# Conv feed-forward of a two-block model: low parts moved from VectorE to GpSimd, and the norm's scale applied to the up half

### Which function is being tuned?

```python
def _rmsnorm(x, g):
    xf = x.astype(jnp.float32)
    y = xf * lax.rsqrt(jnp.mean(xf * xf, axis=-1, keepdims=True) + EPS)
    return (y * g.astype(jnp.float32)).astype(x.dtype)

def _conv_ffn(x, norm_g, w_up, conv_w, conv_b, w_down):
    h = _rmsnorm(x, norm_g)
    up = h @ w_up
    gate, val = up[..., :D_FF], up[..., D_FF:]
    gate = lax.conv_general_dilated(gate, conv_w[:, None, :].astype(gate.dtype), window_strides=(1,),
                                    padding='SAME', dimension_numbers=('NWC', 'WIO', 'NWC'),
                                    feature_group_count=D_FF) + conv_b
    return (jax.nn.silu(gate) * val) @ w_down
...
        x = x + _conv_ffn(x, ffn_norm[layer], ffn_w_up[layer], ffn_conv_w[layer], ffn_conv_b[layer],
                          ffn_w_down[layer])
```

### Which lines change?

It is made of four parts, all in the conv stages:

- the third piece of a weight block of the conv stages (`p == 2`) gets its low part from GpSimd, no longer from VectorE;
- the low part of each hidden tile is made by GpSimd, no longer by VectorE;
- the up half leaves PSUM through VectorE, multiplied by the norm's scale; before, ScalarE copied it unscaled;
- the down result is added to the residual in one VectorE operation; before, it was multiplied by the scale in one and added in a second.

```diff
         def on_pool(bi, p):
-            return p == 2 and blocks[bi][0][0][0][0] not in ("rkv0", "rkv1", "rkv2", "cu0", "cd0", "cu1", "cd1")
+            return p == 2 and blocks[bi][0][0][0][0] not in ("rkv0", "rkv1", "rkv2")
...
         class Hidden:
-            def __init__(self, key, T, lows=None):
-                self.name, self.lows = key, lows or po
+            def __init__(self, key, T):
+                self.name = key
                 self.h, self.l = hidden(key, T)
 
             def ready(self, k):
-                return self.lows["hidden", self.name, k]
+                return po["hidden", self.name, k]
...
-            H = Hidden(stage, T, dv)
+            H = Hidden(stage, T)
...
             def conv_act(w, e):
...
-                        w.wait_ge(dv[stage, "gate", f], *([dv["hidden", stage, f - 2]] if f > 1 else []))
+                        w.wait_ge(dv[stage, "gate", f], *([po["hidden", stage, f - 2]] if f > 1 else []))
                         e.activation(cv[s], gp[s][:, 0:256], ACT.Identity, scale=par(f"cw{n_}0")[:, f:f + 1]).then_inc(*ac.on(stage, "tap", f))
                     else:
-                        w.wait_ge(pe[up, n])
-                        e.activation(ub[s], PS[:, psum[up, n], 0:T], ACT.Copy).then_inc(*ac.on(stage, "up", f))
-                        psum.gone[up, n] = [ac.now()]
                         w.wait_ge(dv[stage, "convolved", f])
...
             def conv_dve(w, e):
...
-                def hidden_dve(f):
-                    w.wait_ge(ac["hidden", stage, f])
-                    e.tensor_tensor(H.l[:, f, :], cv[f % 2], f32(H.h[:, f, :]), SUB).then_inc(*dv.on("hidden", stage, f))
...
-                    if f:
-                        hidden_dve(f - 1)
                     w.wait_ge(ac[stage, "tap", f])
...
                         *dv.on(stage, "convolved", f))
+                    w.wait_ge(pe[up, n])
+                    e.tensor_tensor(ub[s], PS[:, psum[up, n], 0:T], scale, MUL).then_inc(*dv.on())
+                    psum.gone[up, n] = [dv.now()]
                 finish(21)
-                hidden_dve(21)
                 for n, i in enumerate(tiles[dn]):
                     split_low(w, e, i)
                     w.wait_ge(pe[dn, n])
-                    e.tensor_tensor(ub[n % 2], PS[:, psum[dn, n], 0:T], scale, MUL).then_inc(*dv.on())
+                    e.tensor_tensor(X2[:, n, :], X2[:, n, :], PS[:, psum[dn, n], 0:T], ADD).then_inc(*dv.on(*(("n_odd", "input", n) if n_ == 0 else ())))
                     psum.gone[dn, n] = [dv.now()]
-                    w.wait_ge(dv.now())
-                    e.tensor_tensor(X2[:, n, :], X2[:, n, :], ub[n % 2], ADD).then_inc(*dv.on(*(("n_odd", "input", n) if n_ == 0 else ())))
...
             def conv_pool(w, e):
-                for i in (*tiles[up], *tiles[dn]):
+                for n, i in enumerate(tiles[up]):
+                    split_low_pool(w, e, i)
+                    if n % 2 == 0 and n:
+                        f = n // 2 - 1
+                        hidden_pool(w, e, H, f, cv[f % 2], dv[stage, "product", f])
+                hidden_pool(w, e, H, 21, cv[1], dv[stage, "product", 21])
+                for i in tiles[dn]:
                     split_low_pool(w, e, i)
                 po.mark(stage)
```

### What did one profiled run look like?

One profiled execution on the slowest core, in us unless ns is written; L12 is line 12 of the kernel. 1 busy time (PEld: TensorE's weight loads), 2 busy tenths in 40 slices (PEclk: granted clock), 3 DMA queues, 4 the chain that ended last, 5 costly groups with the idle time before them and its releaser, 6 DMA issues.

```text
span 2922.7 us, 58497 instructions
## 1 busy us (share of the span) xinstructions
PE 2609.7 (89%) x25414; PEld 2406.2 (82%) x25414; DVE 2009.8 (69%) x3115; ACT 1565.5 (54%) x2515; POOL 226.8 (8%) x137
## 2 busy tenths in 40 slices
PE   7888997978888689999999999999485799987999
PEld 7757996957876689999999999999384499986999
DVE  4335335874334479999999999999535578556784
ACT  3324433464222367777777777777343366444663
POOL 2002430000000100000000000000042000022000
PEclk9858998977888789999999999999797599998999
DMA  5102442200001269999999999999131045441443
GB/s 219 65 0 95 180 168 107 111 27 4 19 4 61 89 239 358 338 354 344 340 361 333 367 329 353 348 347 359 54 127 65 8 173 182 179 151 45 172 179 119
DMA packets 83273, 538.69 MB, mean 184 GB/s; under 512 B 9488, under 2 KB 9616, under 8 KB 38976
## 3 DMA queue, kind: packets, MB, share of 16 engines
q1 hardware_dynamic: 82368, 530.68, 49.3%
q0 software_dynamic: 640, 4.19, 0.4%
HBM read 533.79 MB, written 1.05 MB: 183 GB/s over the span
## 4 chain that ended last, share of the span: by engine, by line
PE 84%; DVE 9%; ACT 4%; issue 2%; POOL 0%; DMA 0%; DVEq 0%; SPq 0%; POOLq 0%; ACTq 0%
PE ps L571 22%; PE ps L572 21%; PE ps L573 21%; PE ps L1374 2%; PE ps L577 2%; PE ps L1877 1%; DVE sl L526 1%; PE ps L775 1%; PE ps L1368 1%; PE ps L619 1%; PE ps L1359 1%; PE ps L1330 1%; PE ps L670 1%; DVE xl L567 1%; ACT xt L660 1%
## 5 line engine op out<-in xcount | busy, mean ns | idle before, releaser
L2097 DVE TENSOR_TENSOR sl<-ring,sh 128x1024 fp32r<-128x1024 f32 x613 | 735.3, 1220 | 29.4 <-ACT sh L2055 18.0
L2055 ACT ACTIVATE sh<-ring 128x1024 fp32r<-128x1024 f32 x613 | 630.4, 1053 | 2.0 <-DVE xl L1937 1.9
L571 PE MATMUL ps<-xh,sh 128*128 128x256 f32 (+1 forms) x1856 | 547.0, 295 | 77.7 <-DVE xl L567 43.3
L571 PE MATMUL ps<-sh,xh 128*128 128x256 f32 (+2 forms) x2012 | 594.0, 295 | 13.6 <-DVE sl L526 5.8
L572 PE MATMUL ps<-sl,xh 128*128 128x256 f32 (+2 forms) x2012 | 574.5, 286 | 0.0
L573 PE MATMUL ps<-sh,xl 128*128 128x256 f32 (+2 forms) x2012 | 573.8, 285 | 0.0
L572 PE MATMUL ps<-xl,sh 128*128 128x256 f32 (+1 forms) x1856 | 541.6, 292 | 0.0
L573 PE MATMUL ps<-xh,sl 128*128 128x256 f32 (+1 forms) x1856 | 538.9, 290 | 0.0
L571 PEld LDWEIGHTS ps<-xh,sh 128*128 128x128 f32 x1856 | 363.3, 196 | 90.8 <-DVE xl L567 50.9
L526 DVE TENSOR_TENSOR sl<-ring,sh 128x1024 fp32r<-128x1024 f32 (+1 forms) x283 | 359.3, 1287 | 108.2 <-ACT sh L516 108.0
L516 ACT ACTIVATE sh<-ring 128x1024 fp32r<-128x1024 f32 (+1 forms) x341 | 338.8, 1021 | 121.6 <-PE ps L573 112.9
(11 more groups left out here) (552 smaller groups left out, 4175.9 us busy)
## 6 DMA issues: line engine op xcount, KB each, us to landing
ring<-ws_d SPq DMA_DIRECT2D x229, 1024.0 KB, 7.1
ring<-ws_d SPq DMA_DIRECT2D x80, 1536.0 KB, 6.3
ring<-ws_d SPq DMA_DIRECT2D x225, 512.0 KB, 6.8
ring<-ws_d SPq DMA_DIRECT2D x24, 1408.0 KB, 5.9
ring<-ws_d SPq DMA_DIRECT2D x4, 1256.0 KB, 5.5
ring<-ws_d SPq DMA_DIRECT2D x2, 1088.0 KB, 5.8
scan_t<-scn_d POOLq DMA_DIRECT2D x1, 1824.0 KB, 7.6
ring<-ws_d SPq DMA_DIRECT2D x1, 1248.0 KB, 6.1
```

The source lines that it names most:

```text
L571: e.matmul(out, ah, bh, start=start, stop=False)
L2055: e.activation(out, raw(u)[:, a:z], ACT.Copy).then_inc(*af.on("high", u, i))
L2097: e.tensor_tensor(l, raw(u)[:, a:z], f32(h), SUB).then_inc(s_fd if i < 2 else s_fp, 1)
```

### How fast was the old version?

| | |
|---|---|
| median of 3 runs | 2929.69 us (2924.57 to 2930.94) |
| the profiled execution | 2924.57 us |
| its span in the profile | 2922.7 us |
| granted TensorE clock, mean | 0.911 |
| TensorE busy | 2609.7 us, 89% |
| VectorE busy | 2009.8 us, 69% |
| ScalarE busy | 1565.5 us, 54% |
| GpSimd busy | 226.8 us, 8% |

### What did the forecast say?

TensorE was taken to set the pace in both conv feed-forward stages. Handovers +2.2 us, the end -0.46 and the first conv stage's end -0.2 made about +1.5 us (0.05%): 2931 us, range 2924 to 2938.

### What happened to the run time?

Run time went up by 0.58%.

| | before | after |
|---|---|---|
| median of 5 runs | 2929.69 us (2924.57 to 2933.68) | 2946.23 us (2944.88 to 2948.67) |
| ratio, with its 95% interval | | 1.0058 (1.0044 to 1.0074) |
| span of the profiled execution | 2922.7 us | 2945.5 us |
| GpSimd busy | 226.8 us | 393.5 us |
| VectorE busy | 2009.8 us | 2023.3 us |

The change makes the kernel slower by 16.5 us at the medians; the ratio is 1.0058, which is 0.58%. VectorE is busy for longer than before, although low parts were taken from it.

What follows compares the result with a forecast made beforehand.

Steps and rivals of the forecast that it cites:

- no change as the likeliest: Whole kernel: a time within 0.2% of before, chance 0.79; faster by over 0.2% had 0.07, slower 0.14.
- Relieving VectorE buys nothing; its idle share grows.: Up loops of both conv feed-forward stages: TensorE is busy throughout, so taking work off VectorE gains no time.
- hold-ups: Down tiles: GpSimd's pieces, held up by each other and VectorE's traffic, come too late, about 0.8 us each.
- 39.10 us busy of 45.00: Up loop: VectorE's busy time in one stretch read, while TensorE is busy for the whole of it.
- 1.0 to 1.2 us later: Handover from up to down: GpSimd's slower third piece starts TensorE that much later, about +2.2 us for two stages.
- The slower end that the prediction named: GpSimd's pieces late for most of 16 down tiles, adding 13 us, giving 2943 us; slower had chance 0.14.
- 0.46 us less: Very end of the kernel: one VectorE operation goes, the step from 2917.52 to 2917.98.
- The 0.4 us that the prediction thought possible: End of the first conv stage: may give another 0.4 us; the sum counted 0.2 us.

### Why was the prediction wrong?

The prediction gave 2931 us, within 2924 to 2938, and no change as the likeliest; 2946.23 us was measured.

**The main cause, which it missed.** VectorE instructions that read two operands from SBUF and GpSimd instructions that read SBUF do not run at the same time: whichever starts second stands still until the other ends. Each 128x1024 low part that moved to GpSimd saved VectorE 1.22 us and then, as a rule, held up one of its next instructions for about 2 us (2.50 us in place of 0.49). Over the first up loop the moves took 24.5 us of low parts from VectorE and gave it back 32.1 us of standing still (three operations of each feature tile took that much longer at unchanged sizes), and the scaling added 8.7 us, so it fell behind TensorE, which waited 3.9 us for its low parts within that loop and 3.2 us more at its end. With only the third pieces moved it was 16.1 us saved and 26.8 us added. The clearest number: 28 GpSimd subtracts that no instruction waits for, added to the kernel before, cost 46 us (ratio 1.0168), and 28 memsets in their place cost nothing in the stage (its first up loop and handover take 122.9 us with them and without). The Trainium skill states the rule in "SBUF — State Buffer", section "Who interferes with whom": a VectorE instruction with two SBUF inputs contends with a GpSimd instruction that reads SBUF, not with one that only writes it. The traces agree on both halves, 2.12 us for 0.42 beside a subtract and 0.48 us beside a memset.

**"Relieving VectorE buys nothing; its idle share grows."** The first half fits the trace before: over the first up loop and its handover TensorE waited 1.41 of 122.9 us, so there was no more to gain. No run relieves VectorE and leaves all else, so it was not tested by itself. The second half was the step that failed. It counted what left VectorE and took the cost of an instruction on GpSimd as GpSimd's alone: where the prediction spoke of hold-ups, it had VectorE's traffic hold up GpSimd's pieces, and not the reverse. VectorE went from 87% busy to 93%.

**The slack was overrated too.** VectorE's 39.10 us busy of 45.00 looked like 13% to spare. But of its 17 us of idle time in the first up loop of the kernel before, 12.8 us are waits for ScalarE (7.1 for high parts, 4.3 for sigmoids, 1.4 for taps), steps of the chain in which the two take turns; TensorE ended only 0.6 us. With subtracts on GpSimd that nothing waits for, that loop grew by about 20 us and 16.6 us of VectorE's idle time stayed; in the changed kernel 10.2 us stayed, as the waits for high parts left with the third pieces. So it takes both the stretches and the scaling, 0.42 us more a feature tile, to lose time: with both moves to GpSimd and the scaling left on ScalarE, the kernel was level (0.9999, 0.9989 to 1.0008); with the scaling on VectorE and only the hidden low parts moved, it was level as well (0.9988, 0.9967 to 1.0010); with all of it, it lost 16.5 us.

**The handover, "1.0 to 1.2 us later".** The prediction had TensorE wait longer for the third piece before the first down tile, as GpSimd is slower on it. That mechanism was right, and with VectorE not behind it has about that size: with the scaling put back on ScalarE and both moves kept, the wait for GpSimd's 128x768 piece (2.17 us) was 2.25 us against 1.41 us, 0.84 us more. In the changed kernel VectorE and ScalarE reach the handover late, and the wait is 4.59 us, 3.2 us more in each stage.

**The down tiles.** The slower end that the prediction named had most down tiles late by 0.8 us, which made 13 us and a time of 2943 us. That this lies near the measured one is luck, as the mechanism did not occur. No down tile after the first waited for a low part: TensorE was busy 65.30 us of the 65.30 us of the first down stage. But each down stage took 1.9 to 2.0 us more for another reason. Behind the wait of 4.59 us the granted clock of TensorE fell to half for 4 us (busy time by stretch; the third value from the right is the granted clock: 0.73, 0.50, 0.96 and 1.00, where 1.00 is 2.4 GHz and 0.50 is 1.2 GHz):

```profile
2495.30:2499.90 4.60, 0.02 (x1) 0.05 (x1) 4.21 (x3) 2.19 (x3) 3.80 (x2) 0.73 0.33 135
2499.90:2504.00 4.10, 4.10 (x19) 4.10 (x20) 2.35 (x6) 2.42 (x4) 0.73 (x1) 0.50 0.76 280
2504.00:2508.00 4.00, 4.00 (x34) 4.00 (x33) 1.85 (x2) 1.14 (x2) 2.33 (x1) 0.96 0.19 77
2508.00:2512.00 4.00, 4.00 (x36) 4.00 (x35) 0.91 (x2) 1.53 (x3) 0.00 (x0) 1.00 0.87 307
```

At 0.50 it did 19 matmuls in 4.1 us, and at 1.00 36 in 4.0 us. With the scaling back on ScalarE, and a wait of 2.25 us at the same place, the clock stayed at 1.00 and the down tiles took 63.4 us, as before. With the third pieces alone moved, a wait of 4.40 us was followed by down tiles of 65.5 us. So the late handover costs its wait and 2 us more.

**The end, "0.46 us less".** Right: one VectorE operation of 0.42 us follows the last matmul where two did. The 0.4 us that the prediction thought possible at the end of the first conv stage did not come there: the next matmul starts 3.1 us after the last down matmul in both kernels.

**What the prediction had no term for.** The stages between the two conv stages took 3.7 us less. The matmuls there are the same, but more of them ran at a granted clock of 1.00: some 79 of them took 7.05 us at 0.61 before and 4.65 us at 1.00 after, and 16 others 4.97 us at 0.72 before and 3.61 us at 1.00 after. In the seven traces these stages take 177.2 to 177.5 us in the three kernels that add the down result in one operation, and 180.6 to 181.3 us in the four others. That looks like an effect of the change, but no run shows how the change would raise the clock there, so the cause stays open.

The sum by these terms, from the two traces: up loops and handovers +18.4, down tiles +3.9, the end -0.46, the stages between -3.7, about +18 us. The timed medians give +16.5, with an interval of 12.9 to 21.7 us.

### What carries over to other kernels?

Before work moves from VectorE to GpSimd, look at what will run beside it: if VectorE's instructions there read two operands from SBUF and GpSimd's reads SBUF, add GpSimd's net time to VectorE, and compare that with what leaves it (here about 2 us for 1.22). An idle share is slack only as far as the engine downstream ends the waits; waits that a partner in the same chain ends are mostly part of the loop (16.6 of 16.8 us stayed when it slowed down). And the kernel before often shows the price already: its trace had a group of VectorE low parts at 1287 ns on average, where they took 1221 ns in the up loop, in which GpSimd did nothing. The longest took 3412 ns, and one of 3.39 us began 0.47 us behind a GpSimd low part of the same size.

### What did the runs show of the hardware that was not expected?

- The exclusion has no regard to size or engine: a VectorE 128x1024 subtraction that began 0.05 us earlier kept its 1.23 us and stretched GpSimd's to 2.93 us (about 1.75 us without the 1.18 us that it stood still, an estimate from these times); a GpSimd 128x1024 subtraction that came first stretched a 128x256 VectorE instruction from 0.49 to 2.50 us. GpSimd's 128x256 low part took 0.73 us alone and 1.65 us beside a VectorE low part.
- VectorE instructions with one operand in PSUM kept their time in every run: the gate operation took 423 to 429 ns in all seven traces, also where it lay wholly inside a GpSimd 128x1024 low part, as it did seven times in the first up loop of the kernel with both moves and the scaling left on ScalarE.
- After TensorE stood still for 4.59 us its granted clock fell from 1.00 to 0.50 for about 4 us; after waits of 2.25 us and 1.41 us at the same place it did not fall.
